# Output projection of a mixer layer: six of eight row blocks as three fp32r products, pool weights multiplied into the output weights, a 16-column band for the neighbour tile

## Chip, cores and metric

One core of one Trainium2 chip runs the whole kernel in one launch. The metric is the device time of that launch in microseconds (us); lower is better. A block of 128 tokens is called a tile here; PE is the matrix engine (TensorE), DVE is VectorE, ACT is ScalarE, POOL is GpSimd, SP is the engine whose queue issues most transfers (SyncE).

## What is computed

One layer of an encoder over 2048 tokens of width 1024, all in fp32, and a final norm. Cut to what matters here:

```python
h = modulate(rmsnorm(x, norm1_g), shift1, scale1)
q, k, v, u = split(h @ w_in)                 # 512 + 128 + 128 + 512 columns
a = sink_window_attention(rope(q), rope(k), v, sinks)     # window of 128 tokens in chunks of 64
mixed[g] = mean of u[g] over the last (2, 4, 8, 16)[g] tokens - u[g]     # 4 groups of 128 columns
p = (mixed[g] @ pool_w[g]) * pool_scale      # 512 columns
x = x + gate1 * (concat(a, p) @ w_out)       # w_out: 8 row blocks of 128, 4 for a and 4 for p
h2 = modulate(rmsnorm(x, norm2_g), shift2, scale2)
x = x + gate2 * (shared_expert(h2) + routed experts(h2, 8 of 128 by a grouped sigmoid router))
out = rmsnorm(x, final_g)
```

The modulation vectors are `silu(c) @ ada_w + ada_b`. The pooled means reach at most 15 tokens into the tile before.

## The kernel before

The kernel has a set-up, a mixer over 16 tiles, a shared expert over the same tiles, a loop over units of two 64-row blocks of routed experts, and a final norm. Each engine has an instruction stream written out by hand, in the order of the code, with semaphores between them (`W8` is a wait for a count that depends on the tile).

*The mixer* is pipelined over steps: `tiles` (L266) calls `step(i)` for i = -2 to 17; steps 2 to 13 are one loop of hardware instructions, the others are unrolled. In step i PE does, in this order (L1250 to L1371): the transposes of the normed rows `xn` of tile i+1 (L1255, in the helper at L1247); the scores of tile i (L1267); the pool band of tile i (L1276 with the tile's own `u`, L1277 with `uP`, the `u` of the tile before, both 128 columns wide and 128 rows deep); the expert ranks (L1283, L1284); the input projection of tile i+1 as fp32r products of high and low parts (L1295, L1296, L1300); the transposes of `h2` of tile i-1; the transposes of the softmax weights (L1315); the product with the pool weights (L1320); the router matmul of tile i-1 (L1331); P·V (L1340); the transposes of q and k of tile i+1 (L1350, L1351); and the output projection (L1370), `mixT` times `w_out`, eight row blocks by two halves of 512 columns, in fp32. On the chip an fp32 matmul is two passes, and the profile counts each pass as an instruction.

DVE works beside it in the order of L873 to L995: the sum `x1` (L878, L879) once the projection is done, the low parts of the transposed rows (L882, L883), scale and maxima of the scores (L886 to L893), positions of tile i-2 (L898 to L907), `h2` of tile i-1 (L913, L914), the softmax sums (L922 to L925), the copy `mx` of the band out of PSUM (L928), rope (L934 to L937), copies of transposed softmax weights (L940) and of the pool output `yT` (L943), the next `xn` (L947, L948), and the router step of tile i-1 (L956 to L994). ACT copies the transposed rows (L614, L615), does squares and exponentials, copies q, k, u out of PSUM (L636 to L642, with `uP` at L640), the transposed `h2` (L652, L653), the softmax weights (L656), the router's logits (L663), the attention output into `mixT` (L666), and v, qT, kb. SP loads `x` (L395, L404) and stores `x1`, `h2` and the transposed `h2` (L398, L401, L407). `x1` lies in the buffer of `xres`; `h2`, `h2T` and `tmp` have buffers of their own.

*The set-up* streams `ada_w` in 24 pieces; the last 8 are multiplied on PE inside step 0's input projection. After step 0, `last_third` (L996) multiplies gate1 into the first four row blocks of `w_out` (L1000), gate1 and the pool scale into the last four (L1003), and forms the rows of A2 and G2 (gate2). Tile 0's output projection follows the folds block by block.

## Time and profile before

| | us |
|---|---|
| median of 3 runs | 2861.91 |
| lowest and highest run | 2854.65, 2862.7 |
| the profiled execution's own time | 2866.17 |
| its span, first to last instruction | 2864.0 |
| PE busy in the span | 2695.6 (94%) |
| DVE busy in the span | 1439.4 (50%) |

The profile is that of one execution. In its span the set-up runs to about 149 us, where the second tile's step begins, the mixer's tiles to about 737, the shared expert to about 915, the routed experts to about 2790, and the rest is the final norm. The ends of matmuls are modelled and pipelined ones overlap, so the time that a row of matmuls costs is best read from its start to the start of the next row.

### The profile page before, as it was taken

What the parts mean: (1) busy time and instruction counts of PE and PEld (TensorE: products, weight loads), DVE (VectorE), ACT (ScalarE), POOL (GpSimd) and SP (SyncE); (2) the same over time, 40 slices, a digit from 0 to 9 for tenths busy, and PEclk for the clock granted to TensorE, in tenths of its full rate; (3) what the DMA queues carried; (4) which work ended last, traced back from release to release, by engine and by line L of the source; (5) the groups of instructions that cost most, each with busy time, mean ns of one, the idle gap of its engine ahead of it and who ended that gap; (6) DMA issues with size and microseconds to landing.
All of it is one profiled execution on the core that took longest, in us unless ns stands there. A gap on an engine that the chain in (4) does not pass through costs nothing.

```text
span 2864.0 us, 46068 instructions
## 1 busy us (share of the span) xinstructions
PE 2695.6 (94%) x13262; PEld 1240.0 (43%) x13263; DVE 1439.4 (50%) x2384; ACT 823.8 (29%) x1261; POOL 774.3 (27%) x460
## 2 busy tenths in 40 slices
PE   4899999999999999999999999999999999999880
PEld 1577666775444333333333333333333333333330
DVE  4478878777442444444444444444444444444345
ACT  3143434443201222222222222222222222222224
POOL 0012122222120333333322233333233333333230
PEclk7999999999999999999999999999999999999995
DMA  8622121223334765788999887989889867879948
GB/s 330 241 74 66 59 73 60 73 71 123 135 137 157 246 212 171 260 295 298 345 334 343 307 287 255 344 292 346 291 298 336 292 201 256 301 222 338 333 122 352
DMA packets 140068, 664.05 MB, mean 232 GB/s; under 512 B 30257, under 2 KB 31154, under 8 KB 87426
## 3 DMA queue, kind: packets, MB, share of 16 engines
q1 hardware_dynamic: 89810, 528.92, 47.0%
q0 software_dynamic: 50224, 134.69, 20.9%
q8 instruction: 19, 0.31, 0.0%
q14 instruction: 15, 0.12, 0.0%
HBM read 569.52 MB, written 127.01 MB: 243 GB/s over the span
## 4 chain that ended last, share of the span: by engine, by line
PE 85%; DMA 7%; DVE 3%; issue 2%; ACT 2%; SPq 1%; another core or an unknown queue 0%; DVEq 0%; POOLq 0%; ACTq 0%
PE PB L1404 35%; PE PB L1411 18%; PE PB L1370 7%; PE PB L1247 6%; DMA arena<-in_w_up_e 4%; PE PB L1196 3%; PE PB L1300 2%; PE PB L1295 2%; PE PB L1296 2%; PE PB L1220 2%; DMA arena<-in_ada_w 1%; PE PB L1417 1%; PE PB L1331 1%; DMA arena<-acc_tab 1%; PE PB L1267 1%
## 5 line engine op out<-in xcount | busy, mean ns | idle before, releaser
L1404 PE MATMUL PB<-arena 128*64 x2528 | 1111.2, 592 | 1.1 <-DVE arena L1077 1.1
L1405 PE MATMUL PB<-arena 128*64 128x512 f32 x2528 | 1111.2, 592 | 0.0
L583 POOL DMA_INDIRECT acc_tab<-arena,rec x157 | 449.3, 2862 | 1197.9 <-DVE rec L1113 689.6
L1404 PEld LDWEIGHTS PB<-arena 128*64 128x64 f32 x2528 | 346.4, 137 | 722.2 <-issue 722.2
L1411 PE MATMUL PB<-arena 128*64 x1264 | 605.2, 601 | 3.2 <-ACT arena L711 3.2
L1412 PE MATMUL PB<-arena 128*64 128x512 f32 x1264 | 605.3, 601 | 0.0
L1074 DVE COPY arena<-arena 128x4096 f32 x160 | 367.3, 2296 | 133.1 <-DMA arena<-in_w_up_e 68.6
L1110 DVE SCALAR_TENSOR_TENSOR arena<-PB,RW,G 128x512 f32<-128x512 f32 x314 | 221.3, 747 | 272.1 <-PE PB L1412 236.3
L1405 PEld LDWEIGHTS PB<-arena 128*64 128x64 f32 x2528 | 346.4, 137 | 0.0
L541 POOL DMA_INDIRECT rec_tab<-recs,posi x128 | 142.1, 1110 | 671.5 <-DVE recs L907 634.7
L1080 DVE TENSOR_TENSOR arena<-arena,PB 128x256 f32<-128x256 f32 x158 | 96.5, 611 | 405.3 <-ACT arena L702 333.4
L711 ACT COPY arena<-arena 128x2048 f32 x158 | 298.7, 1891 | 0.8 <-issue 0.7
L1411 PEld LDWEIGHTS PB<-arena 128*64 128x64 f32 x1264 | 160.7, 137 | 302.6 <-issue 302.6
L702 ACT ACTIVATE arena<-PB 128x256 f32<-128x256 f32 x158 | 60.6, 384 | 748.3 <-PE PB L1405 738.9
L1077 DVE COPY arena<-PB 128x512 f32<-128x512 f32 x159 | 109.9, 691 | 256.5 <-PE PB L1247 251.4
L1247 PEld LDWEIGHTS PB<-cst,arena 128*128 128x128 f32 x1528 | 166.1, 141 | 150.1 <-issue 142.5
L1370 PE MATMUL PB<-arena 128*128 128x512 f32 x512 | 224.9, 597 | 5.8 <-DVE arena L1000 5.6
L1247 PE MATMUL PB<-cst,arena 128*128 128x128 f32 x1528 | 207.9, 279 | 11.8 <-DVE arena L948 8.6
L549 POOL DMA_INDIRECT arena<-h_tab,rec x161 | 171.5, 1065 | 137.8 <-issue 93.9
L705 ACT ACTIVATE arena<-PB 128x512 f32<-128x512 f32 x159 | 95.2, 599 | 369.6 <-PE PB L1247 362.6
L1412 PEld LDWEIGHTS PB<-arena 128*64 128x64 f32 x1264 | 160.8, 137 | 0.0
L1370 PEld LDWEIGHTS PB<-arena 128*128 128x128 f32 x512 | 96.3, 191 | 123.3 <-issue 118.9
(253 smaller groups left out, 2420.5 us busy)
## 6 DMA issues: line engine op xcount, KB each, us to landing
arena<-in_w_gate_e SPq DMA_DIRECT2D x128, 1024.0 KB
arena<-in_w_up_e SPq DMA_DIRECT2D x128, 1024.0 KB
arena<-in_w_down_e SPq DMA_DIRECT2D x128, 1024.0 KB
arena<-in_ada_w SPq DMA_DIRECT2D x24, 1024.0 KB, 9.1
arena<-in_x SPq DMA_DIRECT2D x32, 512.0 KB, 4.1
acc_tab<-arena SPq DMA_DIRECT2D x32, 512.0 KB, 4.7
arena<-acc_tab SPq DMA_DIRECT2D x6, 2048.0 KB, 22.3
h_tab<-arena SPq DMA_DIRECT2D x16, 512.0 KB
```

Of the source, the lines that this page charges most:

```text
L541: g.indirect_dma_start(rec_tab, bass.IndirectOffsetOnAxis(ap=posi[:, j:j + 1], axis=0), recs[:, j, :].bitcast(i32), None).then_inc(s["st_r ...
L549: g.indirect_dma_start(xg[n % AHEAD], None, h2_tab, bass.IndirectOffsetOnAxis(ap=rec[:, n % UNROLL, 0:1], axis=0), bounds_check=T - 1, oob ...
L583: g.indirect_dma_start(acc_tab, bass.IndirectOffsetOnAxis(ap=rec[:, n, 1:2], axis=0), ys[n % 2], None, bounds_check=2 * T - 1, oob_is_err= ...
L711: nc.scalar.copy(WBD, RING[:, bass.ds(act.snap(at + GUW), HALF)]).then_inc(s["a_cd"], 1)
L1074: V.tensor_copy(WBGf[n % 2], RING[:, bass.ds(at, GUW)]).then_inc(s["v_cg"], 1)
L1110: last_ = V.scalar_tensor_tensor(out=ys[n % 2][:, c * 512:(c + 1) * 512], in0=B[4 + c], scalar=RW[:, bass.ds(b, 1)], in1=G2[:, c * 512:(c ...
L1247: last = tr(B[banks[k // 4]][:, (k % 4) * P:(k % 4 + 1) * P], src[:, k * P:(k + 1) * P], ident)
L1370: last = mm(B[4 + n], mixT[:, k, :], w_out[:, k, n * 512:(n + 1) * 512], start=(k == ks[0]), stop=(k == ks[-1]))
L1404: mm(B[7][0:SUB, :], xTm[:, k, 0:SUB], wa(k), start=(k == 0), stop=(k == KD - 1))
L1405: last = mm(B[7][SUB:P, :], xTm[:, k, SUB:P], WBG[n % 2][:, k], start=(k == 0), stop=(k == KD - 1))
L1411: mm(B[4 + c][0:SUB, :], hT[:, k, 0:SUB], wa(k), start=(k == 0), stop=(k == 1))
L1412: last = mm(B[4 + c][SUB:P, :], hT[:, k, SUB:P], WBD[:, k * D + c * 512:k * D + (c + 1) * 512], start=(k == 0), stop=(k == 1))
```

## The change

- The four blocks of `w_out` that meet the pool output are multiplied by gate1, by the pool scale and, on PE in step 0, by the transposed pool weights (`pool_weights`). The product is kept as a high fp32r part `WHP` (a rounded copy by ACT) and a low part `WLP` (the difference, by DVE). The band's result goes straight into the output projection, so the pool-weight product of each tile goes, with the copies `mx` and `yT`.
- Of the four attention blocks two are kept as high and low parts too (`WHA`, `WLA`); the other two stay fp32. The mixed rows are split into `xh` and `xl` in the same way, and a block is high times high, high times low and low times high.
- In a tile, PE does the pool part of the first half of the columns right after the softmax transposes (`out_pool(i, 0)`), the attention part of it after the transposes of q and k, and then both parts of the second half.
- The band of the neighbour tile has 16 columns and uses rows 96 to 127 of `uP`; only those rows are copied.
- `x`, `x1` and `h2` share one buffer, and so do `tmp` and `h2T`; `qT`, `kb`, the pool weights and G2 lie elsewhere; two constants are computed. SP loads `xres` after the store of `h2` and its transposes instead of after the store of `x1`. G2's row is kept in memory and loaded after the last projection. `w_out`'s lower half is loaded earlier, into `wpf`.
- In the last stage two loads of a group count on one semaphore.

The diff, cut to its core:

```diff
-COLS = dict(ident=P, band0=NPG * P, band=NPG * P, bandp=NPG * P, tri=P, iota=P, base=P,
+EDGE = 16
+COLS = dict(ident=P, band0=NPG * EDGE, band=NPG * P, bandp=NPG * EDGE, iota=P,
...
+        first.append((inside / np.minimum(t + 1, w) - eye)[:, 0:EDGE])
         cur.append(inside / w - eye)
-        prev.append((t - (s - P) < w) / w)
+        prev.append(((t - (s - P) < w) / w)[:, 0:EDGE])
...
-        G2 = sb("G2", [P, D])
-        poolw = sb("poolw", [P, NPG, P])
+        G2 = arena[:, 49792:50816]
+        poolw = arena[:, 22528:23040].rearrange("p (g d) -> p g d", g=NPG)
+        poolwT = arena[:, 23040:23552].rearrange("p (g c) -> p g c", g=NPG)
+        g2_tab = nc.dram_tensor("g2_tab", [1, D], f32).ap()
...
+        def pool_bank(j):
+            return B[1 if j % 2 else 3]
...
+        WHA = over("WHA", 2 * D, 24576, f32r).rearrange("p (k n) -> p k n", k=2)
+        WHP = over("WHP", 4 * D, 28672, f32r).rearrange("p (k n) -> p k n", k=4)
+        WLP = over("WLP", 4 * D, 44672, f32r).rearrange("p (k n) -> p k n", k=4)
+        WLA = over("WLA", 2 * D, 48768, f32r).rearrange("p (k n) -> p k n", k=2)
+        wpf = arena[:, 44672:48768].rearrange("p (k n) -> p k n", k=4)
+        waf = arena[:, 48768:50816].rearrange("p (k n) -> p k n", k=2)
...
+        mixf = arena[:, 34816:34816 + D].rearrange("p (k n) -> p k n", k=KD)
...
+            sp.dma_start(wpf, wo[512:1024, :].rearrange("(j p) n -> p j n", p=P)).then_inc(s["c_wp"], 16)
...
-            sp.dma_start(w_out[:, 4:8, :], wo[512:1024, :].rearrange("(j p) n -> p j n", p=P)).then_inc(s["c_wo1"], 16)
...
-                    W8(sp, "st_x1", 16 * i)
+                    W8(sp, "st_h2", 16 * i)
+                    W8(sp, "p_h2T", i)
+                    if isinstance(i, int) and i == 0:
+                        sp.wait_ge(s["v_fold"], 4)
...
+            def modulation_row():
+                sp.wait_ge(s["v_sum"], 3)
+                for j in range(2):
+                    sp.dma_start(g2_tab[:, 512 * j:512 * (j + 1)], mod_b[64 + 32 * j:65 + 32 * j, 2, :]).then_inc(s["g2_st"], 16)
+
+            def gate2():
+                sp.wait_ge(s["g2_st"], 32)
+                sp.wait_ge(s["p_wo"], NT)
+                sp.dma_start(G2, g2_tab[0:1, :].to_broadcast([P, D])).then_inc(s["g2_ld"], 16)
+
+            tiles(sp, step, between={0: modulation_row, NT - 2: shared_weights, NT - 1: gate2})
...
+                if ok(i):
+                    W8(act, "p_bd", i + 1)
+                    A_(xh[:, 4:8, :], B[7].rearrange("p (a b) -> p a b", a=4), ACT.Copy).then_inc(s["a_mh"], 1)
+                if ok(i + 1):
                     if ok(i):
-                        W8(act, "p_bd", i + 1)
-                        ch.link(A_(uP, uC, ACT.Copy))
+                        ch.link(A_(uP[96:P, :], uC[96:P, :], ACT.Copy))
                     A_(uC[:, 0:256], B[5][:, 256:512], ACT.Copy)
                     A_(uC[:, 256:512], B[6][:, 0:256], ACT.Copy).then_inc(s["a_u"], 1)
+                    if isinstance(i, int) and i == -1:
+                        act.wait_ge(s["p_pw"], 1)
+                        A_(poolwT, B[7].rearrange("p (a b) -> p a b", a=4), ACT.Copy).then_inc(s["a_pw"], 1)
+                    if isinstance(i, int) and i == 0:
+                        for j in range(8):
+                            act.wait_ge(s["p_po"], j + 1)
+                            A_(WHP[:, j // 2, (j % 2) * 512:(j % 2 + 1) * 512], pool_bank(j), ACT.Copy).then_inc(s["a_po"], 1)
...
-                    A_(mixT[:, 0:4, :], B[0].rearrange("p (a b) -> p a b", a=4), ACT.Copy).then_inc(s["a_aT"], 1)
+                    A_(xh[:, 0:2, :], B[0][:, 0:256].rearrange("p (a b) -> p a b", a=2), ACT.Copy)
+                    A_(mixf[:, 2:4, :], B[0][:, 256:512].rearrange("p (a b) -> p a b", a=2), ACT.Copy).then_inc(s["a_aT"], 1)
...
+            def out_high():
+                for k in range(2):
+                    act.wait_ge(s["v_fold"], k + 1)
+                    A_(WHA[:, k, :], waf[:, k, :], ACT.Copy).then_inc(s["a_wh"], 1)
...
+                if j == 0:
+                    v.wait_ge(s["g2_ld"], 16)
...
+                    if isinstance(i, int) and i == 0:
+                        v.wait_ge(s["c_wt"], 16)
+                        v.wait_ge(s["c_wp"], 16)
+                        for g_ in range(NPG):
+                            V.scalar_tensor_tensor(out=wpf[:, g_, :], in0=wpf[:, g_, :], scalar=pscale[:, g_:g_ + 1], in1=G1, op0=ALU.mult, op1=ALU.mult).then_inc(s["v_sc"], 1)
...
-                    W8(v, "st_h2", 16 * (i - 1))
-                    W8(v, "p_h2T", i - 1)
+                    W8(v, "st_x1", 16 * i)
+                    W8(v, "st_hT", 16 * (i - 1))
...
-                    W8(v, "p_bd", i + 1)
-                    V.tensor_copy(mx, B[7].rearrange("p (a b) -> p a b", a=4)).then_inc(s["v_mx"], 1)
...
+                    W8(v, "a_mh", i + 1)
+                    V.tensor_tensor(xl[:, 4:8, :], B[7].rearrange("p (a b) -> p a b", a=4), xhf[:, 4:8, :], ALU.subtract).then_inc(s["v_ml"], 1)
+                if isinstance(i, int) and i == 0:
+                    for j in range(8):
+                        v.wait_ge(s["a_po"], j + 1)
+                        ns = slice((j % 2) * 512, (j % 2 + 1) * 512)
+                        V.tensor_tensor(WLP[:, j // 2, ns], pool_bank(j), WHP[:, j // 2, ns].bitcast(f32), ALU.subtract).then_inc(s["v_po"], 1)
...
-                    V.tensor_copy(mixT[:, 4:8, :], B[7].rearrange("p (a b) -> p a b", a=4)).then_inc(s["v_yT"], 1)
...
+                    W8(v, "a_aT", i + 1)
+                    V.tensor_tensor(xl[:, 0:2, :], B[0][:, 0:256].rearrange("p (a b) -> p a b", a=2), xhf[:, 0:2, :], ALU.subtract).then_inc(s["v_al"], 1)
...
-                for k in range(4):
+                for k in range(2):
+                    V.tensor_tensor(waf[:, k, :], w_out[:, k, :], G1, ALU.mult).then_inc(s["v_fold"], 1)
+                for k in range(2, 4):
                     V.tensor_tensor(w_out[:, k, :], w_out[:, k, :], G1, ALU.mult).then_inc(s["v_fold"], 1)
-                v.wait_ge(s["c_wo1"], 16)
-                for k in range(4, KD):
-                    V.scalar_tensor_tensor(out=w_out[:, k, :], in0=w_out[:, k, :], scalar=pscale[:, k - 4:k - 3], in1=G1, op0=ALU.mult, op1=ALU.mult).then_inc(s["v_fold"], 1)
+                for k in range(2):
+                    v.wait_ge(s["a_wh"], k + 1)
+                    V.tensor_tensor(WLA[:, k, :], waf[:, k, :], WHA[:, k, :].bitcast(f32), ALU.subtract).then_inc(s["v_wl"], 1)
...
+            def pool_weights():
+                pe.wait_ge(s["a_pw"], 1)
+                pe.wait_ge(s["v_sub"], 1)
+                for j in range(8):
+                    pe.wait_ge(s["v_sc"], j // 2 + 1)
+                    W8(pe, "v_po", j - 1)
+                    mm(pool_bank(j), poolwT[:, j // 2, :], wpf[:, j // 2, (j % 2) * 512:(j % 2 + 1) * 512],
+                       start=True, stop=True).then_inc(s["p_po"], 1)
+                pe.wait_ge(s["v_po"], 8)
+
+            def out_pool(i, n):
+                cs = slice(n * 512, (n + 1) * 512)
+                W8(pe, "a_mh", i + 1)
+                for k in range(4, KD):
+                    mm(B[4 + n], xh[:, k, :], WHP[:, k - 4, cs], start=(k == 4), stop=False)
+                    mm(B[4 + n], xh[:, k, :], WLP[:, k - 4, cs], start=False, stop=False)
+                W8(pe, "v_ml", i + 1)
+                for k in range(4, KD):
+                    mm(B[4 + n], xl[:, k, :], WHP[:, k - 4, cs], start=False, stop=False)
+
+            def out_attention(i, n):
+                cs = slice(n * 512, (n + 1) * 512)
+                W8(pe, "a_aT", i + 1)
+                if isinstance(i, int) and i == 0:
+                    pe.wait_ge(s["v_fold"], 4)
+                for k in range(2, 4):
+                    mm(B[4 + n], mixf[:, k, :], w_out[:, k, cs], start=False, stop=False)
+                if isinstance(i, int) and i == 0:
+                    pe.wait_ge(s["a_wh"], 2)
+                    pe.wait_ge(s["v_wl"], 2)
+                for k in range(2):
+                    mm(B[4 + n], xh[:, k, :], WHA[:, k, cs], start=False, stop=False)
+                    mm(B[4 + n], xh[:, k, :], WLA[:, k, cs], start=False, stop=False)
+                W8(pe, "v_al", i + 1)
+                for k in range(2):
+                    last = mm(B[4 + n], xl[:, k, :], WHA[:, k, cs], start=False, stop=(k == 1))
+                return last
...
-                        mm(B[7][:, cs], uC[:, cs], bd[:, cs], start=True, stop=False)
-                        last = mm(B[7][:, cs], uP[:, cs], C("bandp")[:, cs], start=False, stop=True)
+                        cs, es = slice(g_ * P, (g_ + 1) * P), slice(g_ * EDGE, (g_ + 1) * EDGE)
+                        edge, rest = slice(g_ * P, g_ * P + EDGE), slice(g_ * P + EDGE, (g_ + 1) * P)
+                        if isinstance(i, int) and i == 0:
+                            mm(B[7][:, rest], uC[:, cs], C("band")[:, rest], start=True, stop=True)
+                            last = mm(B[7][:, edge], uC[:, cs], C("band0")[:, es], start=True, stop=True)
+                        else:
+                            mm(B[7][:, cs], uC[:, cs], C("band")[:, cs], start=True, stop=False)
+                            last = mm(B[7][:, edge], uP[96:P, cs], C("bandp")[96:P, es], start=False, stop=True)
...
-                    W8(pe, "v_mx", i + 1)
-                    W8(pe, "c_wt", 32)
-                    for g_ in range(NPG):
-                        last = mm(B[7][:, g_ * P:(g_ + 1) * P], poolw[:, g_, :], mx[:, g_, :], start=True, stop=True)
-                    last.then_inc(s["p_py"], 1)
+                    if ok(i + 1):
+                        W8(pe, "a_qk", i + 2)
+                    out_pool(i, 0)
...
+                    out_attention(i, 0)
                     if ok(i + 1):
-                        W8(pe, "a_qk", i + 2)
                         W8(pe, "a_u", i + 2)
-                    first = isinstance(i, int) and i == 0
-                    ks = (0, 1, 2, 3, 4, 5, 6, 7) if first else (4, 5, 6, 7, 0, 1, 2, 3)
-                    for n in range(2):
-                        if n == 1 and ok(i + 1):
-                            W8(pe, "a_v", i + 2)
-                        if n == 1 and isinstance(i, int) and i == NT - 1:
-                            W8(pe, "sh_h", 1)
-                        for k in ks:
-                            if n == 0 and k == 0:
-                                W8(pe, "a_aT", i + 1)
-                            if n == 0 and first:
-                                W8(pe, "v_fold", k + 1)
-                            last = mm(B[4 + n], mixT[:, k, :], w_out[:, k, n * 512:(n + 1) * 512], start=(k == ks[0]), stop=(k == ks[-1]))
-                    last.then_inc(s["p_wo"], 1)
+                        W8(pe, "a_v", i + 2)
+                    if isinstance(i, int) and i == NT - 1:
+                        W8(pe, "sh_h", 1)
+                    out_pool(i, 1)
+                    out_attention(i, 1).then_inc(s["p_wo"], 1)
```

## Rows read from the trace of the kernel before

**Rows 1.** The page: span, busy time by engine, lines of the chain that ended last.
```profile
span 2864.0 us, 46068 instructions
...
PE 2695.6 (94%) x13262; PEld 1240.0 (43%) x13263; DVE 1439.4 (50%) x2384; ACT 823.8 (29%) x1261; POOL 774.3 (27%) x460
...
PE PB L1404 35%; PE PB L1411 18%; PE PB L1370 7%; PE PB L1247 6%; DMA arena<-in_w_up_e 4%; PE PB L1196 3%; PE PB L1300 2%; PE PB L1295 2%; PE PB L1296 2%; PE PB L1220 2%; DMA arena<-in_ada_w 1%; PE PB L1417 1%; PE PB L1331 1%; DMA arena<-acc_tab 1%; PE PB L1267 1%
```

**Rows 2.** Windows: stage, length, busy PE, PEld, DVE, ACT, POOL, PE clock, DMA.
```profile
371.27:410.50 39.23, 38.48 (x216) 27.69 (x216) 31.74 (x77) 16.42 (x34) 8.69 (x8) 1.00 0.20 67
...
128.20:144.60 16.40, 16.19 (x33) 6.41 (x34) 9.40 (x9) 0.00 (x0) 0.00 (x0) 0.91 0.33 132
```

**Rows 3.** Timeline of PE in that tile: start, duration, engine, line, operation, tiles, count.
```profile
387.33 0.49 PE L1276 MATMUL PB<-cst,arena 128*128 128x128 f32 x2
...
389.22 0.22 PE L1283 MATMUL PB<-c 128*128 128x128 bf16 x1
...
404.05 1.04 PE L1315 MATMUL PB<-cst,arena 128*128 128x128 f32 x8
404.92 1.06 PE L1320 MATMUL PB<-arena,poolw 128*128 128x128 f32 x8
406.73 2.05 PE L1331 MATMUL PB<-arena 128*128 128x128 f32 x16 [0.75 <-ACT arena L653]
408.71 1.09 PE L1340 MATMUL PB<-arena 128*64 128x256 f32 x8
409.73 0.66 PE L1350 MATMUL PB<-cst,arena 128*128 128x128 f32 x4
```

**Rows 4.** Chain that ended last, same tile: start, duration, piece.
```profile
371.27 13.73 PE PB L1370 x32
...
393.21 1.81 PE PB L1300 x8
```

**Rows 5.** Timeline of ACT in the same tile.
```profile
405.04 0.38 ACT L641 ACTIVATE arena<-PB 128x256 f32<-128x256 f32 x1
...
409.86 0.60 ACT L666 ACTIVATE arena<-PB 128x512 f32<-128x512 f32 x1 [0.76 <-PE PB L1340]
```

**Rows 6.** Timeline of DVE in the same tile; the last row is from the next tile.
```profile
372.85 0.22 DVE L956 TENSOR_SCALAR arena<-arena 128x128 f32<-128x128 f32 x1
...
385.13 0.69 DVE L878 TENSOR_TENSOR arena<-PB,arena 128x512 f32<-128x512 f32 x1 [1.41 <-PE PB L1370]
...
387.03 0.69 DVE L882 TENSOR_TENSOR XT<-PB,XT 128x512 fp32r<-128x512 f32 x1 [0.61 <-ACT XT L615]
...
396.47 1.29 DVE L913 SCALAR_TENSOR_TENSOR arena<-arena,smallc 128x1024 f32<-128x1024 f32 x1 [0.20 <-DVE smallc L855]
...
401.38 1.22 DVE L925 TENSOR_TENSOR arena<-arena,smallc 128x1024 f32<-128x1024 f32 x1
...
404.63 0.33 DVE L934 TENSOR_TENSOR arena<-arena,trig 128x160 f32<-128x160 f32 x1 [1.43 <-issue]
...
406.74 0.69 DVE L940 COPY arena<-PB 128x512 f32<-128x512 f32 x1 [1.09 <-remote]
...
447.44 0.69 DVE L940 COPY arena<-PB 128x512 f32<-128x512 f32 x1 [2.55 <-remote]
```

**Rows 7.** Transfers: the stores of acc_tab, count, size, median us to landing.
```profile
acc_tab<-arena SPq DMA_DIRECT2D x32, 512.0 KB, 4.7
```

**Rows 8.** Timeline of step 0 and the start of step 1, all engines.
```profile
118.86 1.09 PE L1315 MATMUL PB<-cst,arena 128*128 128x128 f32 x8
...
126.81 4.63 DVE L1000 TENSOR_TENSOR arena<-arena 128x1024 f32<-128x1024 f32 x4 [2.02 <-DMA arena<-in_w_out]
...
128.18 16.57 PE L1370 MATMUL PB<-arena 128*128 128x512 f32 x32 [5.62 <-DVE arena L1000]
...
149.17 1.09 PE L1247 MATMUL PB<-cst,arena 128*128 128x128 f32 x8 [0.79 <-DVE G L822]
```

**Rows 9.** Timeline of step 15, the last tile's softmax transposes.
```profile
715.98 1.97 PE L1315 MATMUL PB<-cst,arena 128*128 128x128 f32 x8 [2.09 <-DVE arena L925]
```

119 lines of the change are left out of this document (59 added, 60 removed).

## The prediction, made before the changed kernel was run

> **What bounds the kernel now.** I read the page first: in a span of 2864.0 us the matrix engine (PE) is busy for 94%, and the chain that ended last lies on PE for the most part; its first two lines, L1404 and L1411, belong to the routed experts, which the change doesn't touch [rows 1]. The line that it rewrites, L1370, has 7% of that chain. So I looked next at the stage where L1370 runs, the token tiles of the mixer, in the table by windows: a tile in the loop lasts 39.23 us, PE is busy for 38.48 of them, VectorE for 31.74 and ScalarE for 16.42 [rows 2]. PE bounds a tile, and 0.75 us of the tile is one wait: the router matmul L1331 waits until ScalarE's L653 has copied the transposed rows [rows 3]. VectorE has some 7 us of room, and how much of it stands in one closed chain decides how far the tile can shrink. The reader is to see there that both engines matter.
>
> **The prices of a product.** In the chain, 32 passes of L1370 take 13.73 us, 0.429 each, and eight fp32r products of L1300 over the same 512 columns take 1.81 us, 0.226 each [rows 4]. An fp32 product is two passes, 0.858; three fp32r products are 0.679.
>
> **PE's part of a tile.**
> 1. Output projection: before, 32 passes, 13.73 us. After, two blocks stay fp32 (8 passes, 3.43) and six become 6 x 3 x 2 = 36 fp32r products (8.15): 11.58. Saved: 2.15.
> 2. The pool-weight product L1320 goes: it has the form of the transposes L1315, which take 404.92 - 404.05 = 0.87 [rows 3]. Saved: 0.87.
> 3. The band for the neighbour tile (L1277): the whole band takes 389.22 - 387.33 = 1.89, so its eight neighbour passes take half, 0.95 [rows 3]. They become 16 columns wide on 32 rows, but stay eight passes with eight weight loads. Between 0 (the load sets the pace) and 0.95 (the passes vanish) I take 0.3, nearer the first, since every pass still loads 128 columns of weights. The Trainium skill (TensorE: Matmul & The Clock Gate, LDWEIGHTS (loading the stationary operand)) speaks against this edit: the time of a load goes with its columns, and 32 rows cost what 128 do. No run here shows a load of 32 rows by 128 columns yet. By that sentence the saving would be 0.
> 4. The first pool part now stands between the transposes L1315 and the router, so the 0.75 us wait for L653 is covered by 12 x 0.226 = 2.72 us of products. What is late next doesn't reach it: ScalarE gets one more copy (about 0.5 us) ahead of L653. Saved: 0.75.
> 5. A new wait: after the query transposes (L1350, 0.66) the attention part comes at once, where the pool part stood in between. ScalarE starts L666 0.13 us after PE goes on to L1350 [rows 3, 5] and now writes it as two halves, 0.38 each as L641 does [rows 5], the second about 0.27 after the first: 0.13 + 0.65 + 0.04 = 0.82 after the start of L1350. Added: about 0.2.
>
> PE alone would then need 39.23 - 2.15 - 0.87 - 0.3 - 0.75 + 0.2 = 35.4.
>
> **VectorE's chain.** It loses two PSUM copies (mx, and yT) and gains two subtractions, a long one of 0.69 as L940 and a short one of about 0.4: busy time hardly moves, 31.4. But the short one waits for the attention output (semaphore a_aT), and behind it in VectorE's queue stands the whole router step, which starts at L956. So a ring closes: router, x1 (L878), low parts (L882), scores, h2, softmax (ends with L925), and then on PE the softmax transposes, pool part, router and P·V, on ScalarE the attention copies, and back. From L956 to the end of L925 is 402.60 - 372.85 = 29.75, less the waits 1.41 and 0.61, which go because the output projection and the fp32r copies now end before VectorE is there: 27.73 [rows 6]. Then 0.06 to PE, transposes 0.87, pool part 2.72, router 408.71 - 406.73 = 1.98, P·V 409.73 - 408.71 = 1.02 [rows 3], the attention copies 0.82, the subtraction 0.35 until the next may start: **35.55**. Beside the PE stretch VectorE does rope (from L934), the long subtraction, a PSUM copy and the next tile's xn, some 5.7 us, against 7.4 there. This cover is thin: L940 starts at 406.74, although the transposes that it waits for end at 405.09, 1.65 us earlier [rows 3, 6]. VectorE's idle time before it is 1.09 here and up to 2.55 in the loop's twelve tiles [rows 6], so the release is 1.65 to 3.1 us late. Where it is 3.1 late the ring grows by up to 0.7. I add 0.15 on average: **35.7 us a tile**, 3.5 less than 39.23. VectorE sets the pace by a hair, and PE follows.
>
> The tiles of steps 1 to 14 have this form: 14 x 3.5 = **49 us saved**.
>
> **Other queues.** One buffer now holds x, x1 and h2. VectorE waits for the store of x1 before it writes h2 there: the store lands in 4.7 us [rows 7], and the first write of that step, L913, comes 10 us after x1 (396.47 against 386.4) [rows 6]. SP loads the next x only after h2's store and transposes: 396.47 + 3 + two transfers of 4.7 = 409, and it is read at 385.13 + 35.7 = 421. What stands behind it on SP, the hT store, waits for a copy that ends no sooner. Priced at 0; if the cover went, each late microsecond would enter VectorE's ring. The uP copy takes 32 rows instead of 128: a gain between 0 and 0.5, priced at 0, as ScalarE isn't what the ring waits for there. The semaphores folded in the last stage: 0. G2 goes through memory and is loaded once after the last output projection, one load of x1's size (4.7 us at most), whose first reader stands behind shared products: 0.
>
> **Tile 0 pays.** Before, PE ends the softmax transposes there from 118.86 on, waits for the weights, starts L1370 at 128.18 when the fold L1000 gives the first block, and begins tile 1 at 149.17 [rows 8]. The clock is 0.91 in the fold's stretch [rows 2]. After, eight fp32 products (0.86) pass through two banks, each followed by a ScalarE copy (0.60 as L666) and a VectorE subtraction (0.69 as L940), with about 0.3 of hand-overs: 2.45 a pair of banks, 9.8 for four, and 1.2 until the first: the transposes start near 130. Pool part, P·V, query transposes: 135. Meanwhile VectorE's queue: transposed copy, xn, the short subtraction until 135.7, then four folds of 1.16 (L1000: 4.63 for 4) until 140.4, two low parts until 142.8. PE: two fp32 blocks until 142.2, the rest of the half until 144.3, the second half 5.8, 150.1; the spread of the modulation now has two rows, 1.7, and its copy 0.7: tile 1 starts near **153**, 4 later. The old load of the lower weight rows is off this path, as it is issued earlier. The pace of that stretch is the least sure term: 1 if the copies overlap better, 8 if PE runs at half speed after both waits, as it does in step 15. The scaling of the pool rows (four of 1.2) lies beside PE's input projection; the four transposes of the pool weights (0.87 for eight passes, 1.8 at half speed) stand where PE waits for the first tile's fp32r copies: 0.
>
> **Step 15** has no input projection to cover VectorE, which reaches x1 about 2 us after the projection's end instead of at once. PE waited there already: 2.09 us before L1315, which then takes 1.97 where 1.04 is usual [rows 3, 9]. It loses the 2 us and wins about as much in the projection: 0, from -2 to +3.
>
> **Sum.** -49 + 4 + 0 = **-45 us**. Against the profiled execution's own 2866.17 us (span 2864.0) that is 2821; that execution stands 4.3 above the median of 2861.91, and its excess lies in nothing that the change touches, so I take 45 from the median: **2817 us**.
>
> **Rivals.**
> - *VectorE's ring closes wider.* If the late release of L940 falls on every tile and one more hand-over costs, the pace is 36.7, and tile 0 pays 8: -35 + 8 = -27, 2835. For it: the late releases, up to 3.1 us, that nothing in the profile explains. Against: most are at 1.65. Chance 0.2.
> - *PE sets the pace and the short band is nearly free.* PE alone is then 34.75; the ring would have to be shorter than worked out, by hand-overs that I counted twice: 14 x 4.4 = 62, less 4, 2804. Chance 0.14. The sentence on weight loads above excludes it by that rule: PE would be 35.7.
> - *Slower: the release of the softmax transposes comes later still.* ScalarE's and VectorE's PSUM copies wait for it, and P·V, the attention copy, and behind them the router step stand in line. VectorE's own path from the release to the short subtraction is 4 us, PE's and ScalarE's from the end of the transposes 6.4, so a release up to 2.4 us late is free and each microsecond beyond it lengthens the ring by one; from 6.1 on a tile is longer than now. At 7 us it is 0.9 longer: 2862 + 13 + 4 = 2879. Chance 0.03.
> - *The change doesn't do what it says*: fp32r products of the new weights run at the fp32 pass's 0.429. Then 36 x 0.203 = 7.3 a tile more than above, a loss of 3.8 x 14 = 53: 2915. Against: L1300's rows at 0.226 have the same form and place. Chance 0.01.
> - The forecast's own case: 0.62, from 2806 to 2826.
>
> **How the numbers follow.** The likeliest case gives 2817. The range reaches to both neighbouring cases and takes in the 8 us by which the three runs differ: 2799 to 2838. About 0.3%, 8.6 us, can be told from no change: 2853 is reached by the first three cases together, 0.96 less what tile 0 and unknown waits could add, 0.93; same 0.03; slower 0.04.
>
> **What would show it.** Right: a tile of 35.5 to 36 us in the windows; the fp32r products of the output line at 0.226; no wait at the router matmul; VectorE no longer waiting for the output projection at x1 but for the attention copy at the short subtraction; tile 1 starting 2 to 6 us later. Wrong: a tile above 37 or under 35, PE waiting over 1 us a tile at the softmax transposes, or neighbour passes that last as long as before while PE is the bound.

## The result, and the profile of the changed kernel

The changed kernel takes **2842.29 us** (median of 5 runs, 2837.07 to 2843.55) against 2861.91 before (5 runs, 2854.65 to 2862.91); the ratio is 0.9935 [0.9919, 0.9950]. It is 19.6 us faster, where 45 had been forecast: 2842 lies above the range of 2799 to 2838. Between the two profiled executions, fourteen tiles of the mixer (first neighbour pass of step 1 to that of step 15) go from 549.6 to 523.3 us, 26.3 less, and step 1 starts 3.0 later. The profiled executions differ by 29.1 in all (2866.17 and 2837.07), the medians by 19.6. Of the 29.1, 22.3 stand ahead of the routed experts, whose first line starts at 891.9 in place of 914.2, and the rest behind it. There the change touches only two loads of a group that now count on one semaphore, and in the eleven profiled executions of this document the time from that line to the end is 1940 to 1954 us, in no order by kernel. So a few us between two totals say little by themselves; the mixer's tiles say more.

The page of the changed kernel shows the same picture as [rows 1]: PE is the engine of the chain, and the experts' lines (now L1496 and L1503) lead it (in the fences below, `...` stands for lines left out).

```profile
span 2835.0 us, 46309 instructions
...
PE 2679.2 (95%) x13342; PEld 1276.3 (45%) x13343; DVE 1439.6 (51%) x2391; ACT 843.3 (30%) x1304; POOL 793.3 (28%) x460
```

So I went on to the windows, as for the kernel before: thirteen tiles of the mixer together, then two neighbouring tiles, then three short stretches of one tile (length, busy time of each engine, PE's granted clock, share and rate of the DMA).

```profile
191.74:678.39 486.65, 485.76 (x2841) 388.97 (x2840) 404.06 (x981) 218.11 (x447) 115.68 (x104) 0.98 0.22 80
...
254.78:291.66 36.88, 36.81 (x219) 29.46 (x219) 31.34 (x77) 17.20 (x36) 8.66 (x8) 1.00 0.20 71
291.66:330.00 38.34, 38.27 (x219) 30.63 (x219) 31.35 (x77) 17.20 (x36) 8.67 (x8) 0.96 0.19 69
379.00:381.30 2.30, 2.30 (x14) 1.85 (x14) 2.30 (x5) 1.15 (x2) 0.00 (x0) 1.00 0.47 187
381.30:386.00 4.70, 4.70 (x17) 3.79 (x17) 4.56 (x10) 1.89 (x3) 0.00 (x0) 0.64 0.24 96
386.00:390.00 4.00, 4.00 (x20) 3.30 (x19) 3.70 (x10) 3.82 (x7) 0.60 (x1) 1.00 0.00 0
```

The mean tile is 486.65 / 13 = 37.43 us; 35.7 was forecast. Two things are to be seen. PE has no idle time left (36.81 of 36.88), so VectorE's ring is not what sets the pace. And tiles of about 36.9 and 38.3 us take turns: in the longer ones the granted clock is down. In the tile of the three short stretches it falls near 381.4, where the band passes end (in all six long tiles it falls within 0.3 us of that place): until 384.7 the products of the input projection start 0.43 us apart where 0.23 is usual (the rows at 382.13 and 382.55 below), that is at the lower of the two levels (1.2 of 2.4 GHz), and the mean over the 4.70 us is 0.64. In the loop tile of [rows 2] it was 1.00.

PE's timeline shows tile 0 with the start of step 1, then one loop tile with the band passes of the same step, and two products of the next tile, where the clock is down (start, duration, engine, line, operation, tiles, rows*columns of the weights, shape, count, idle time before).

```profile
127.76 1.09 PE L1417 MATMUL PB<-cst,arena 128*128 128x128 f32 x8 [1.41 <-DVE WLP L987]
...
138.50 3.75 PE L1324 MATMUL PB<-arena 128*128 128x512 f32 x4 [5.16 <-DVE arena L1054]
...
152.15 1.09 PE L1338 MATMUL PB<-cst,arena 128*128 128x128 f32 x8 [0.79 <-DVE arena L860]
...
341.55 0.49 PE L1376 MATMUL PB<-cst,arena 128*128 128x128 f32 x2
341.96 0.39 PE L1377 MATMUL PB<-cst,arena 32*128 32x16 f32 x2
342.28 0.49 PE L1376 MATMUL PB<-cst,arena 128*128 128x128 f32 x2
...
344.50 0.23 PE L1383 MATMUL PB<-c 128*128 128x128 bf16 x1
...
360.32 0.47 PE L1312 MATMUL PB<-WHP,XT 128*128 128x512 f32 x1
...
363.17 1.95 PE L1431 MATMUL PB<-arena 128*128 128x128 f32 x16
...
366.56 0.27 PE L1453 MATMUL PB<-cst,arena 128*128 128x128 f32 x1
366.90 1.98 PE L1324 MATMUL PB<-arena 128*128 128x512 f32 x4
...
370.11 0.40 PE L1312 MATMUL PB<-WHP,XT 128*128 128x512 f32 x1
...
372.86 1.88 PE L1324 MATMUL PB<-arena 128*128 128x512 f32 x4
...
374.80 0.40 PE L1330 MATMUL PB<-WLA,XT 128*128 128x512 f32 x1
...
375.96 1.04 PE L1338 MATMUL PB<-cst,arena 128*128 128x128 f32 x8
...
382.13 0.63 PE L1396 MATMUL PB<-WI,XT 128*128 128x512 f32 x1
382.55 0.63 PE L1395 MATMUL PB<-WI,XT 128*128 128x512 f32 x1
```

VectorE's rope of step 0, from which the length of tile 0 is counted further down, in the kernel before and in the changed one:

```profile
118.76 0.33 DVE L934 TENSOR_TENSOR arena<-arena,trig 128x160 f32<-128x160 f32 x1 [12.65 <-ACT arena L637]
...
116.03 0.33 DVE L976 TENSOR_TENSOR arena<-arena,trig 128x160 f32<-128x160 f32 x1 [10.87 <-ACT arena L659]
```

The whole band, L1376 to L1383, takes 344.50 - 341.55 = **2.95 us**, against 1.89 in [rows 3]. The neighbour passes have become smaller and the stretch longer: 0.73 us for a pair of lines where it was 0.47. Why can be read from the weight loads of the same stretch, which the profile has as an engine of its own.

```profile
341.54 0.30 PEld L1376 LDWEIGHTS PB<-cst,arena 128*128 128x128 f32 x2 [0.17 <-issue]
341.96 0.29 PEld L1377 LDWEIGHTS PB<-cst,arena 32*128 32x128 f32 x2
342.28 0.30 PEld L1376 LDWEIGHTS PB<-cst,arena 128*128 128x128 f32 x2
```

A row counts two loads or two passes, and where the two lines change each load begins at the very moment at which its own matmul begins in the timeline (341.96, 342.28): it no longer goes on beside the passes ahead. That it waits until these are through is a reading; the profile models the ends of passes and doesn't show them. In the kernel before, all loads of the band but the first began beside the passes ahead of them. Its first load has the same mark, and there PE comes from the scores, which use 64 rows (two rows of PEld and one of PE):

```profile
387.33 0.30 PEld L1276 LDWEIGHTS PB<-cst,arena 128*128 128x128 f32 x2 [0.17 <-issue]
387.54 0.30 PEld L1277 LDWEIGHTS PB<-cst,arena 128*128 128x128 f32 x2
...
387.65 0.39 PE L1277 MATMUL PB<-cst,arena 128*128 128x128 f32 x2
```

The load of L1277 starts at 387.54, the passes for which it is meant at 387.65. So the kernel before already had such steps, this one at the change from 64 to 128 rows and one at the change from 128 to 64 just ahead of it (385.81); the change adds eight of them in each tile.

### The profile page after: what moved, and what is told of

Read it like the earlier page. It is cut to its first block, busy times and chain, and to the rows that moved or that the text cites. A ratio compares the mean times of both kernels' runs of the same rounds, so it can differ in the third digit from the quotient of the medians.

```text
span 2835.0 us, 46309 instructions
## 1 busy us (share of the span) xinstructions
PE 2679.2 (95%) x13342; PEld 1276.3 (45%) x13343; DVE 1439.6 (51%) x2391; ACT 843.3 (30%) x1304; POOL 793.3 (28%) x460
## 4 chain that ended last, share of the span: by engine, by line
PE 88%; DMA 6%; DVE 3%; issue 1%; ACT 1%; SPq 1%; DVEq 0%; ACTq 0%; POOLq 0%
PE PB L1496 36%; PE PB L1503 19%; PE PB L1338 6%; PE PB L1249 3%; DMA arena<-in_w_up_e 3%; PE PB L1395 3%; PE PB L1396 3%; PE PB L1400 3%; PE PB L1324 2%; PE PB L1273 2%; PE PB L1509 1%; DMA arena<-in_ada_w 1%; PE PB L1312 1%; PE PB L1313 1%; PE PB L1316 1%
## 5 line engine op out<-in xcount | busy, mean ns | idle before, releaser
L1496 PE MATMUL PB<-arena 128*64 x2528 | 1110.9, 592 | 1.1 <-DVE arena L1131 1.1
L605 POOL DMA_INDIRECT acc_tab<-arena,rec x157 | 470.7, 2998 | 1171.9 <-DVE rec L1167 775.6
L1496 PEld LDWEIGHTS PB<-arena 128*64 128x64 f32 x2528 | 346.4, 137 | 721.4 <-issue 721.4
L1503 PE MATMUL PB<-arena 128*64 x1264 | 605.3, 601 | 2.7 <-ACT arena L750 2.7
L1164 DVE SCALAR_TENSOR_TENSOR arena<-PB,RW,arena 128x512 f32<-128x512 f32 x314 | 221.3, 747 | 271.3 <-PE PB L1504 216.5
L1503 PEld LDWEIGHTS PB<-arena 128*64 128x64 f32 x1264 | 160.7, 137 | 301.8 <-issue 301.8
L1395 PE MATMUL PB<-WI,XT 128*128 128x512 f32 (+1 forms) x384 | 139.0, 375 | 0.3 <-ACT XT L637 0.3
L1396 PE MATMUL PB<-WI,XT 128*128 128x512 f32 (+1 forms) x384 | 136.0, 367 | 0.0
```

Of the source, the lines that this page charges most:

```text
L605: g.indirect_dma_start(acc_tab, bass.IndirectOffsetOnAxis(ap=rec[:, n, 1:2], axis=0), ys[n % 2], None, bounds_check=2 * T - 1, oob_is_err= ...
L1164: last_ = V.scalar_tensor_tensor(out=ys[n % 2][:, c * 512:(c + 1) * 512], in0=B[4 + c], scalar=RW[:, bass.ds(b, 1)], in1=G2[:, c * 512:(c ...
L1395: mm(B[4 + n][:, 0:w], xh[:, k, :], w_hi[:, k, cs], start=(k == 0), stop=False)
L1396: mm(B[4 + n][:, 0:w], xh[:, k, :], w_lo[:, k, cs], start=False, stop=False)
L1496: mm(B[7][0:SUB, :], xTm[:, k, 0:SUB], wa(k), start=(k == 0), stop=(k == KD - 1))
L1503: mm(B[4 + c][0:SUB, :], hT[:, k, 0:SUB], wa(k), start=(k == 0), stop=(k == 1))
```

## The experiments

**Which property of the short pass costs?** Theory A says the change between 32 and 128 rows; B says that 16 columns are too few; C says that VectorE's ring sets the tile and the band doesn't matter. Three kernels alter only the neighbour pass of the changed kernel, one puts the short pass alone into the kernel before, and one only its 32 rows.

*128 rows, 16 columns.*

```diff
-   ch.link(A_(uP[96:P, :], uC[96:P, :], ACT.Copy))
+   ch.link(A_(uP, uC, ACT.Copy))
...
-   last = mm(B[7][:, edge], uP[96:P, cs], C("bandp")[96:P, es], start=False, stop=True)
+   last = mm(B[7][:, edge], uP[:, cs], C("bandp")[:, es], start=False, stop=True)
```

> The changed kernel with the neighbour pass reading all 128 rows again (uP is copied whole), still 16 columns wide. Theory A, the passes that read rows 96 to 127 alone cost more, because PE goes between a 32-row and a 128-row pass eight times in a tile: the stretch from the first band pass to the ranking (2.95 us in the changed kernel, 1.89 before) falls to 1.9 or less, the granted clock stays at 1.00 in every loop tile, the tile goes from 37.57 to about 35.8, and the time from 2842 to about 2816. Theory B, a pass of 16 columns is too short to cover the next weight load: the stretch stays near 2.95 and the time near 2842. Theory C, VectorE's ring sets the tile and the band stretch only fills idle time: the stretch may fall but the tile stays at 37.57 and the time near 2842.

Measured: **2821.67 us** (2819.00 to 2830.79), ratio to before 0.9877 [0.9857, 0.9897]. PE's timeline of this kernel:

```profile
334.08 0.49 PE L1376 MATMUL PB<-cst,arena 128*128 128x128 f32 x2
334.41 0.29 PE L1377 MATMUL PB<-cst,arena 128*128 128x16 f32 x2
...
335.89 0.22 PE L1383 MATMUL PB<-c 128*128 128x128 bf16 x1
...
351.19 1.09 PE L1417 MATMUL PB<-cst,arena 128*128 128x128 f32 x8 [0.32 <-issue]
```

Its weight loads:

```profile
334.08 0.30 PEld L1376 LDWEIGHTS PB<-cst,arena 128*128 128x128 f32 x2 [0.17 <-issue]
334.30 0.30 PEld L1377 LDWEIGHTS PB<-cst,arena 128*128 128x128 f32 x2
```

Two rows of VectorE's timeline, for the ring below:

```profile
358.65 0.42 DVE L998 TENSOR_TENSOR XT<-PB,XT 128x256 fp32r<-128x256 f32 x1 [0.31 <-ACT arena L699]
...
370.56 0.69 DVE L918 TENSOR_TENSOR arena<-PB,arena 128x512 f32<-128x512 f32 x1 [0.71 <-DVE smallc L1047]
```

And its windows, thirteen tiles and one:

```profile
189.67:658.15 468.48, 462.46 (x2842) 374.18 (x2840) 403.03 (x981) 215.74 (x447) 115.36 (x104) 1.00 0.24 83
...
334.41:370.48 36.07, 35.69 (x221) 28.82 (x220) 31.35 (x76) 17.08 (x35) 8.65 (x8) 1.00 0.20 73
```

The stretch is 1.81 us, the load of L1377 starts 0.11 ahead of its passes, the clock is 1.00 through all thirteen tiles, and their mean is 468.48 / 13 = 36.04. Theory A holds: same outputs, same columns, four times the rows, and 20.6 us less than the changed kernel in the medians; in the traces the fourteen tiles take 19.3 less (503.9 in place of 523.3). C is out. The width is worth little: 1.81 against 1.89 with 128 columns.

*128 rows, 64 columns.*

```diff
-   bandp=NPG * EDGE
+   bandp=NPG * 64
...
-   prev.append(((t - (s - P) < w) / w)[:, 0:EDGE])
+   prev.append(((t - (s - P) < w) / w)[:, 0:64])
...
-   ch.link(A_(uP[96:P, :], uC[96:P, :], ACT.Copy))
+   ch.link(A_(uP, uC, ACT.Copy))
...
-   last = mm(B[7][:, edge], uP[96:P, cs], C("bandp")[96:P, es], start=False, stop=True)
+   last = mm(B[7][:, g_ * P:g_ * P + 64], uP[:, cs], C("bandp")[:, g_ * 64:(g_ + 1) * 64], start=False, stop=True)
```

> The changed kernel with the neighbour pass at 128 rows and 64 columns (four times the width). Theory A: stretch at or below 1.9, time about 2816 as with 16 columns. Theory B: between 1.9 and 2.95, time 2820 to 2835, faster than the kernel with 128 rows and 16 columns. Theory C: 2842.

Measured: 2828.32 us (2817.45 to 2833.26), ratio 0.9884 [0.9865, 0.9904], the same as with 16 columns within the intervals; stretch 337.74 - 335.91 = 1.83 us. The median alone lies in the range that B gave and above A's 2816, but B wanted this kernel faster than the one with 16 columns, and it isn't: its fourteen tiles take 504.4 us, those with 16 columns 503.9. Of the 9.9 us by which its profiled execution is longer, 6.9 lie behind the start of the routed experts, where the code is the same. B is out too.

*32 rows, 16 columns, but four band passes first and then four neighbour passes.*

```diff
    for g_ in range(NPG):
-       mm(B[7][:, cs], uC[:, cs], C("band")[:, cs], start=True, stop=False)
-       last = mm(B[7][:, edge], uP[96:P, cs], C("bandp")[96:P, es], start=False, stop=True)
+       mm(B[7][:, cs], uC[:, cs], C("band")[:, cs], start=(g_ == 0), stop=False)
...
+   for g_ in range(NPG):
...
+       last = mm(B[7][:, edge], uP[96:P, cs], C("bandp")[96:P, es], start=False, stop=(g_ == NPG - 1))
```

> The changed kernel with the same eight passes in another order: four band passes, then the four neighbour passes of 32 rows and 16 columns; one change of row group in the place of seven. Theory A: most of the 1.06 us goes, stretch 1.6 to 2.1, time 2815 to 2822. Theory B: four short passes in a row are at least as bad, stretch 2.9 or more, time 2842 or above. Theory C: 2842.

Measured: 2824.10 us (2821.01 to 2830.95), ratio 0.9884 [0.9864, 0.9903].

```profile
331.90 1.16 PE L1376 MATMUL PB<-cst,arena 128*128 128x128 f32 x8
332.99 1.06 PE L1381 MATMUL PB<-cst,arena 32*128 32x16 f32 x8
333.98 0.23 PE L1387 MATMUL PB<-c 128*128 128x128 bf16 x1
```

2.08 us: with the same short passes, 0.87 of the 1.06 us is gone once they stand together, and the granted clock is 1.00 over the loop tiles here as well. It is the order that costs, not the short pass itself. The sizes agree: eight changes cost 2.95 - 1.81 = 1.14 us, 0.14 each, and this order keeps two of them, into the short passes and out of them, which makes 1.81 + 0.28 = 2.09. Yet even in a row the eight short passes take 0.99 us, hardly less than the eight band passes ahead of them (332.99 - 331.90 = 1.09).

*The short pass alone, in the kernel before.*

```diff
-   last = mm(B[7][:, cs], uP[:, cs], C("bandp")[:, cs], start=False, stop=True)
+   edge = slice(g_ * P, g_ * P + 16)
+   last = mm(B[7][:, edge], uP[96:P, cs], C("bandp")[96:P, edge], start=False, stop=True)
```

> The kernel before with this one part of the change alone: the neighbour pass reads rows 96 to 127 and writes 16 columns. Theories A and B: the stretch goes from 1.89 to 2.95; as the tile before has 0.75 us of idle PE at the router, which cannot be used twice, the tile grows by 0.3 to 1.1 us, and by 0.7 more if the granted clock falls in every second tile: time 2866 to 2889. Theory C: within 3 us of 2862.

Measured: 2880.52 us (2874.11 to 2883.94), ratio 1.0075 [1.0059, 1.0090]: this part of the change, by itself, makes the kernel **slower by 19 us**. In the traces the fourteen tiles take 13.6 more (563.2 us in place of 549.6); no trace shows where the rest of the medians' 19 lies. The stretch is 2.95; the wait at the router, 0.75 in [rows 3], takes part of it:

```profile
413.58 2.05 PE L1332 MATMUL PB<-arena 128*128 128x128 f32 x16 [0.40 <-ACT arena L653]
```

Most tiles last 39.95 us, three of fourteen 41.5, again with a lower granted clock (0.96 from 392.25 to 433.82).

*32 rows and the full 128 columns, in the kernel before.*

```diff
-   last = mm(B[7][:, cs], uP[:, cs], C("bandp")[:, cs], start=False, stop=True)
+   last = mm(B[7][:, cs], uP[96:P, cs], C("bandp")[96:P, cs], start=False, stop=True)
```

> The kernel before with a neighbour pass of 32 rows (96 to 127) and the full 128 columns. Theory A (a weight load for another row group waits for the pass ahead of it; a load within one group does not): the stretch of eight passes is 2.9 to 3.3 us, as with 16 columns or a little longer, against 1.89 with 128 rows; time 2875 to 2890. Rival B (it is the narrow output that costs): 1.9 us and 2862.

Measured: 2883.94 us (one run) against 2865.56 before on the same chip.

```profile
398.54 0.49 PE L1276 MATMUL PB<-cst,arena 128*128 128x128 f32 x2
398.95 0.48 PE L1277 MATMUL PB<-cst,arena 32*128 32x128 f32 x2
399.37 0.49 PE L1276 MATMUL PB<-cst,arena 128*128 128x128 f32 x2
```

A pair of lines takes 0.83, the stretch 401.87 - 398.54 = 3.33 us where the clock holds. With this the square is full: 128 rows 1.89 (128 columns) and 1.81 (16), 32 rows 3.33 and 2.95. The rows decide. All these passes read rows 96 to 127; other groups of rows were not tried.

**Is VectorE's ring a bound?** With 128 rows PE waits again, 0.32 us at the softmax transposes. The next two kernels take work off the ring, one with the short pass and one without. In the diff attention_low() stands for L998 and its wait for a_aT.

```diff
-   A_(PT[:, 0:4, :], B[0].rearrange("p (a b) -> p a b", a=4), ACT.Copy).then_inc(s["a_PT"], 1)
+   A_(PT[:, 0:4, :], B[0].rearrange("p (a b) -> p a b", a=4), ACT.Copy)
+   A_(PT[:, 4:8, :], B[1].rearrange("p (a b) -> p a b", a=4), ACT.Copy).then_inc(s["a_PT"], 1)
...
-   W8(v, "p_PT", i + 1)
-   V.tensor_copy(PT[:, 4:8, :], B[1].rearrange("p (a b) -> p a b", a=4)).then_inc(s["v_PT"], 1)
...
-   attention_low()
    link(V.tensor_scalar_add(scores, scores, 1.0))
    link(V.reciprocal(scores, scores))
+   attention_low()
```

> The changed kernel, short neighbour pass kept, with VectorE relieved in the ring that I took for its second bound: ScalarE copies both halves of the transposed softmax weights (the 0.69 us copy leaves VectorE), and the low part of the attention values is made after the reciprocal of the router's scores. Theory A (TensorE alone sets the tile of the changed kernel, with the short pass and the clock): no change, 2838 to 2846, tiles 36.9 and 38.3 in turn. Rival C (VectorE's ring sets it): 5 us or more faster.

Measured: 2837.65 us (2831.81 to 2843.86), ratio 0.9912 [0.9893, 0.9931], an interval that overlaps the changed kernel's. The tiles are 36.69 and 38.28, 0.2 less where the clock holds and nothing where it falls, and of the fourteen five are long instead of six; 484.01 / 13 = 37.23 in place of 37.43. In the changed kernel the ring is worth no more than these 0.2 us.

```profile
192.00:676.01 484.01, 483.08 (x2840) 387.56 (x2840) 394.83 (x968) 223.85 (x460) 115.52 (x104) 0.98 0.22 79
```

> The kernel with 128 rows and 16 columns, with the same relief of VectorE. There TensorE is busy 35.69 of 36.07 us and waits 0.32 us at the softmax transposes: a ring of TensorE (softmax transposes to the values product, 7.5 us) and VectorE (low part of the attention values, routing, softmax, 28.6 us). Theory: with the relief the ring is shorter by about 0.7 to 1.0 us, TensorE becomes the bound at 35.7, the idle time at the softmax transposes goes, time 2814 to 2818. Rival: the wait moves to another place of TensorE (the values product or the low part), tile 36.0, 2821.

Measured: 2819.05 us (2812.00 to 2827.65), ratio 0.9841 [0.9819, 0.9862], against 0.9877 [0.9857, 0.9897] without the relief: the times overlap, the windows don't.

```profile
193.60:656.79 463.19, 461.51 (x2841) 374.69 (x2840) 394.59 (x968) 222.78 (x460) 122.75 (x104) 1.00 0.23 83
```

463.19 / 13 = 35.63 us a tile, 0.41 less than with 128 rows alone, and the softmax transposes of the loop wait for nothing, where they waited 0.32 us. So with the band repaired, the ring did cost, and its size was 0.4 us.

**Tile 0.** There the attention part of the output projection waits 5.16 us for the gate to be multiplied into its weights. Both of the next kernels build on the last one. The set-up ahead of tile 0 ends earlier in one execution than in the next (rope starts between 112.8 and 119.8 us in the eleven profiled ones), so the length of tile 0 is counted from rope to the start of step 1. In the kernel that they build on that is 155.28 - 119.43 = 35.85 us:

```profile
119.43 0.32 DVE L977 TENSOR_TENSOR arena<-arena,trig 128x160 f32<-128x160 f32 x1 [10.88 <-ACT arena L659]
```

In the first of the two, the multiplications stand between VectorE's subtractions for the folded pool weights, and ScalarE's high parts (not shown) between its copies.

```diff
     for j in range(8):
         V.tensor_tensor(WLP[:, j // 2, ns], pool_bank(j), WHP[:, j // 2, ns].bitcast(f32), ALU.subtract).then_inc(s["v_po"], 1)
+        if j % 2:
+            v.wait_ge(s["c_wo0"], 32)
+            k = j // 2
+            V.tensor_tensor(waf[:, k, :] if k < 2 else w_out[:, k, :], w_out[:, k, :], G1, ALU.mult).then_inc(s["v_fold"], 1)
...
-    v.wait_ge(s["c_wo0"], 32)
-    for k in range(2):
-        V.tensor_tensor(waf[:, k, :], w_out[:, k, :], G1, ALU.mult).then_inc(s["v_fold"], 1)
-    for k in range(2, 4):
-        V.tensor_tensor(w_out[:, k, :], w_out[:, k, :], G1, ALU.mult).then_inc(s["v_fold"], 1)
```

> The kernel of the run before this one, and in tile 0 the four multiplications of the attention weights by the gate stand between VectorE's subtractions for the folded pool weights, where it waits 1.0 to 1.3 us four times, and ScalarE makes the two high parts there too. Theory (the 5.16 us wait of the output product in tile 0 is for VectorE's order, not for the load of the weights): step 1 starts 2 to 5 us earlier, time 2 to 5 us below that of the run before this one. Rival (the weights land too late, or what follows waits for the modulation row anyway): step 1 starts where it did, no change.

Measured: 2820.31 us (2810.62 to 2820.63), ratio 0.9838 [0.9819, 0.9857]: nothing gained. VectorE's timeline has the reason:

```profile
116.09 0.32 DVE L976 TENSOR_TENSOR arena<-arena,trig 128x160 f32<-128x160 f32 x1 [10.86 <-ACT arena L659]
...
124.40 1.22 DVE L991 TENSOR_TENSOR arena<-arena 128x1024 f32<-128x1024 f32 x1 [4.83 <-DMA arena<-in_w_out]
```

The weights land at 124.4. The wait went from the product to the multiplication, and the folded pool weights queued behind it; step 1 started 2.7 us earlier (152.57 against 155.28), but only because the set-up had ended 3.3 earlier. Counted from rope, tile 0 takes 152.57 - 116.09 = 36.48 us, 0.6 more than without the edit.

In the second, one multiplication stands before the last pair of subtractions and three behind it (against the first of the two):

```diff
-        if j % 2:
+        for k in {5: (0,), 7: (1, 2, 3)}.get(j, ()):
             v.wait_ge(s["c_wo0"], 32)
-            k = j // 2
...
```

> As the run before, but the multiplications of the attention weights by the gate stand two subtractions later on VectorE (one before the last pair, three behind it), since there VectorE waited 4.83 us for the weights to land at 124.4 us. Theory (the load lands at 124 us whatever VectorE does; only work placed behind that time is free): the wait for the weights is under 1 us, the first output product of tile 0 waits under 1 us for the multiplications (5.16 us in the changed kernel), step 1 starts 3 to 5 us earlier than in the run before (147.5 to 149.5 us), time 2813 to 2818. Rival (the modulation row, which is made on TensorE behind tile 0 and which step 1 needs, comes no earlier): step 1 starts at 152 or later, time 2819 to 2821.

Measured: **2808.57 us** (2804.43 to 2810.62), ratio to before 0.9805 [0.9786, 0.9823], the fastest of all and below its forecast. VectorE's rope and PE in tile 0:

```profile
117.47 0.33 DVE L975 TENSOR_TENSOR arena<-arena,trig 128x160 f32<-128x160 f32 x1 [10.87 <-ACT arena L659]
...
129.06 1.09 PE L1415 MATMUL PB<-cst,arena 128*128 128x128 f32 x8 [1.41 <-DVE WLP L986]
...
138.38 0.47 PE L1327 MATMUL PB<-WHA,XT 128*128 128x512 f32 x1 [1.69 <-DVE WLA L1055]
...
148.34 1.09 PE L1336 MATMUL PB<-cst,arena 128*128 128x128 f32 x8 [0.79 <-DVE arena L859]
```

The 5.16 us wait is gone and 1.69 remain for the low parts. From rope, tile 0 takes 148.34 - 117.47 = 30.87 us, 5.0 less than in the kernel that it builds on and about as long as in the kernel before (149.17 - 118.76 = 30.41). The shorter wait makes 3.5 of the 5.0. The clock makes the rest: behind the 5.16 us of idle time the granted clock was 0.76 from the first fp32 pass of the attention part to that of its second half (141.74 to 149.51, 7.77 us without idle time); here it is 1.00 from 134.71 to 142.56, 7.85 us with the 1.69 in them. The tiles are as in the kernel it builds on (462.81 / 13 = 35.60). So the edit is worth 5 of the 10.5 us between the medians; the others are not shown to be its work.

## Why the prediction was wrong, step by step

The sign was right and so was the mechanism of the gain, but the sum was 25 us too large. The step that failed is **number 3 of PE's part**: "the band for the neighbour tile". It was priced from how long a pass and its load last, between 0 and -0.95 us, with a loss excluded without a reason. What the pass does to its neighbours was left out. Measured: +1.06 us in every one of 14 tiles, 1.36 more than forecast, 19 us. With it comes a second loss that no step had: in six of the fourteen tiles the granted clock falls behind the alternating passes, and such a tile lasts some 1.45 us longer (38.3 against 36.85), 9 us. Together 28; 4 of them (14 x 0.3) were room that PE was to have under the ring's pace, which leaves 24. In the traces the fourteen tiles took 523.3 us where 14 x 35.7 = 499.8 were forecast, 23.5 more. The two agree in part by luck: the output products lost another 14 x 0.35 = 5 (below), and smaller terms on the other side, such as three tiles at the ends of the mixer that are shorter than the rest, make up for it. The kernel with 128 rows undoes this step alone: 14 x (2.95 - 1.81) = 16, and the clock's 9, of which VectorE's ring keeps some 14 x 0.35 = 5, make 20; measured 20.6 in the medians and 19.3 in the fourteen tiles. At 2821.67 us it lies inside the range given.

The signs against it could have been read before. The trace had the load at 387.33, which starts only with its own pass, where PE goes from 64 rows to 128. The first loads of the scores (385.81), of P·V (408.71) and of the query transposes (409.73) start so too, and at each of these places the rows*columns of the weights change (128*128, 64*64, 128*64). And the Trainium skill has a sentence on it that the prediction passed over: TensorEngine Tiling (Array Packing), Key Properties, says that "Mode switching requires drain", that is, going from one split of the array's rows to another empties the engine. The loads shown above agree with it. The sentence of the Trainium skill that I did weigh (TensorE: Matmul & The Clock Gate, LDWEIGHTS (loading the stationary operand)) is borne out as well, 0.29 us for two loads of 32 rows and 0.30 for two of 128, but it bears on the load's length and not on when it may start.

The other terms, from the rows of the changed kernel:

- *Output products:* 363.17 - 360.32 = 2.85 and 375.96 - 366.90 = 9.06, together 11.91 where 11.58 was worked out: 1.8 saved, not 2.15. The fp32r products do run at 0.23, and the step from fp32 passes to them costs nothing: from 372.86 to 374.80 four passes and one product take 1.94, just 4 x 0.429 + 0.226. The missing 0.33 is spread: 0.14 in the first pool part (2.85 for 12 products, worked out 2.72), 0.14 in the first attention part (370.11 - 366.90 = 3.21, worked out 3.07), and 0.06 in the second half. Both of the larger pieces stand right behind transposes; why is open.
- *Pool product and router wait:* both gone, as said. There is no idle time at L1431.
- *New wait behind the query transposes:* 366.90 - 366.56 = 0.34 where it was 410.33 - 410.23 = 0.10 before, so 0.24; forecast 0.2.
- *Their sum* without the band: with 1.8 saved in the products, and 1.81 from 404.92 to 406.73 in [rows 3] for the pool product and the wait (1.62 were worked out), 39.23 - 1.8 - 1.81 + 0.24 = 35.86, and with the band's 1.06 it is 36.9: the shorter tile.
- *VectorE's ring:* forecast 35.7 and said to set the pace by a hair. In the changed kernel it doesn't. With the band repaired it does: 36.04 a tile, PE busy 35.69 and idle before the softmax transposes; taking work off it gives 35.63. Its form was right, its length 0.35 short. PE's and ScalarE's part fits (358.65 - 351.19 = 7.46 and 0.34 until the next operation, 7.8 as forecast); VectorE's doesn't: the 1.41 us idle time before x1 [rows 6] was taken off whole, and 0.71 of it stays before L918, where the profile names the last operation of VectorE's own routing step (L1047) as what is waited for.
- *Other queues:* nothing shows a wait for the shared buffer or for G2, as priced.
- *Tile 0:* forecast +4, step 1 at 153; measured 152.15, +3.0. That this is so near is luck: in this execution the set-up had ended 2.7 us earlier than in that of the kernel before. From rope to step 1 it takes 152.15 - 116.03 = 36.12 us in place of 30.41, 5.7 more.
- *Step 15:* forecast 0; from its first neighbour pass to the first line of the routed experts 213.5 us, before 212.6.
- *Rivals:* none of them was this one. A rival in which a smaller pass costs more was missing; "the short band is nearly free" was the opposite of it. Of the signs of being wrong, "a tile above 37" came true, and "neighbour passes that last as long as before while PE is the bound" did in effect: their rows still last 0.39 us each, and the stretch is longer.

Why the granted clock falls behind the alternating passes isn't settled. It fell in all four kernels that alternate 32 and 128 rows (the changed one, the same with VectorE relieved, and the kernel before with either 32-row pass), in some tiles only, and stayed at 1.00 over the loop tiles in all that don't alternate them, the grouped one with its 32-row passes among them. So the alternation brings it on; how is not shown. In both kinds PE goes through the band without a wait for another engine.

## What to carry to other kernels

In this kernel a matmul pass that reads fewer rows was not a smaller pass: look in the weight-load timeline whether its load still starts beside the pass ahead. If passes of different row groups take turns, keep the full rows and narrow only the columns, or put passes of the same rows together. And an early multiplication helps only behind the time at which its operand lands: moved two places too far forward it gained nothing, moved to just behind the landing it cut a wait of 5.16 us to 1.69, and the granted clock stayed up behind it.

## What the runs showed of the hardware

- Eight passes at alternating rows (128, 32) take 2.95 us, at equal rows 1.81 to 1.89, and grouped by rows 2.08: about 0.14 us for a change of rows. Two loads of 32 x 128 weights last 0.29 us, two of 128 x 128 0.30.
- A narrower output saves little here: 16 columns for 128 make the stretch 0.08 us shorter with 128 rows, 0.38 with 32 rows in turn with 128.
- Going from fp32 passes to fp32r products costs nothing: four passes and the first product took 1.94 us, the sum of their usual times. The first product's own row starts beside the last pass, so such a stretch is read from its start to the start of the row behind it.
- The softmax transposes are released late inside the loop: with 128 rows they start at 351.19 and both ScalarE and VectorE, idle by then, go on at 354.43, 3.24 later; in tile 14, whose code stands outside the loop, they start at 639.32 and VectorE goes on at 640.95, at most 1.63 later. The reason wasn't tried.
